# Where layer 1's gate, second shift and second scale are made: on TensorE in its own mixer, or by DVE in layer 0's FFN

### What does this kernel compute?

```python
c_act = jax.nn.silu(c)
for l in range(DEPTH):                       # DEPTH = 2
    ada = c_act @ w_ada[l] + b_ada[l]        # (1, 1024) @ (1024, 6144)
    sh1, sc1, gt1, sh2, sc2, gt2 = [t[:, None, :] for t in jnp.split(ada, 6, axis=-1)]
    u = x * (1.0 + sc1) + sh1
    y = mixer(u, cos, sin, w_in[l], ...)     # attention and a convolution of 31 taps, gated
    x = layer_norm(DN_ALPHA * x + (1.0 + gt1) * y, ln_mix_g[l], ln_mix_b[l])
    u = x * (1.0 + sc2) + sh2
    h = jnp.square(jax.nn.relu(u @ w_up[l])) @ w_down[l]
    x = layer_norm(DN_ALPHA * x + (1.0 + gt2) * h, ln_ffn_g[l], ln_ffn_b[l])
```

### What does the change do?

In layer 1, v = 2, 3 and 4 are no longer made by `mod_rows` and `mod_sum`. Their 24 chunks are transferred and accumulated in layer 0's FFN, together with the 16 chunks of v = 0 and 1: up to six chunks in a step f, each one just after the low part of a weight group, into `ada_rest`, which DVE clears before the FFN. In layer 1's mixer PE makes one sum for each of the three vectors (`rest_sum`). Layer 0's mixer keeps the halves.

```diff
+        NEXT = [(v, k) for k in range(DC) for v in (0, 1)]
+        REST = [(v, k) for k in range(DC) for v in (2, 3, 4)]
+        AHEAD = [[]]
+        for f in range(1, T_FF):
+            n = 3 if f < 5 else 2 if f < 7 else 0
+            taken = sum(map(len, AHEAD))
+            first = sum(v < 2 for step in AHEAD for v, _ in step)
+            AHEAD.append(NEXT[first:first + n] + REST[taken - first:taken - first + (6 if f < 7 else 4) - n])
+        ITEMS = [item for step in AHEAD for item in step]
+        fill_of = {item: Pos(4 * HALVES + i) for i, item in enumerate(ITEMS)}
+        accumulator = lambda v: ada_first[:, v, :] if v < 2 else ada_rest[:, v - 2, :]
...
 SP, layer 1's mixer (all half_bias and half_rows alike):
-                half_bias(0)
-                half_rows(0)
+                if l == 0:
+                    half_bias(0)
+                    half_rows(0)
...
 SP, FFN:
+                def ahead(f, i):
+                    if l < LAYERS - 1 and i < len(AHEAD[f]):
+                        v, k = AHEAD[f][i]
+                        n = fill_of[v, k]
+                        ada_fill(n, Pos(n.k // 2), l + 1, k, 1, slice(v * D, (v + 1) * D), D)
+
                 def up(f, pos):
                     for g in range(4):
+                        if f > 1:
+                            ahead(f - 1, 4 + g)
                         weights(pos + g, w_up, g * KG * P, ...)
 
                 def down(f, pos):
                     for t in range(2):
                         for g in range(2):
+                            if f + 1 < T_FF:
+                                ahead(f + 1, 2 * t + g)
                             weights(pos + (2 * t + g), w_down, ...)
...
                 for f in range(T_FF - 1):
-                    if l < LAYERS - 1:
-                        next_first(f + 1)
                     up(f + 1, Pos(at + 4, (l, G1), (f, 8)))
+                    if f == 0 and l < LAYERS - 1:
+                        sp.wait_ge(rest_zero, 1)
+                        for v in range(3):
+                            sp.dma_start(ada_rest[0:1, v, :], dr["b_ada"][l + 1:l + 2, (2 + v) * D:(3 + v) * D]).then_inc(rest_b_in, 16)
                     gate2_rows(f + 1)
                     down(f, Pos(at + 8, (l, G1), (f, 8)))
...
 DVE, ahead of the FFN and in it:
+                if l < LAYERS - 1:
+                    dve.memset(ada_rest[:, 0:3, :], 0.0)
+                    dve.drain().then_inc(rest_zero, 1)
...
+                def ahead(f, i):
+                    if l == LAYERS - 1 or i >= len(AHEAD[f]):
+                        return
+                    v, k = AHEAD[f][i]
+                    n = fill_of[v, k]
+                    if k == 0:
+                        dve.wait_ge(*((next_b_in, 32) if v < 2 else (rest_b_in, 48)))
+                    dve.wait_ge(ada_in[n.slot(4)], ...)
+                    dve.drain()
+                    dve.scalar_tensor_tensor(accumulator(v), ada_raw[:, n.slot(4), :], c_act[:, k:k + 1], accumulator(v),
+                                             ALU.mult, ALU.add).then_inc(ada_used[n.slot(2)], 1)
...
 DVE, hidden(f), the second four groups of a step:
-                        split(after)
+                        for g in range(4):
+                            split(after + g, 1)
+                            ahead(f, 4 + g)
...
-                    if l < LAYERS - 1:
-                        if 0 < f < T_FF - 1:
-                            next_chunk(f + 1)
...
 DVE, the first four groups of step f:
                     for g in range(0, 4, 2):
-                        split(Pos(at + g, (l, G1), (f, 8)), 2)
-                        if f == 1 and l < LAYERS - 1:
-                            next_chunk(g // 2)
+                        for h in range(g, g + 2):
+                            split(Pos(at + h, (l, G1), (f, 8)), 1)
+                            ahead(f, h)
...
 PE, the mixer (mod_rows(1), mod_sum(0), mod_sum(1) alike; in layer 1 rest_sum(0..2) in their places):
+                def rest_sum(v, banks):
+                    pe.wait_ge(rest_done, 1)
+                    if v == 2:
+                        pe.wait_ge(ada_taken, layer(l, 0, SUMS).count(3))
+                    sum_rows(banks, ada_rest[:, v, :], True)
+
-                mod_rows(0)
+                if l == 0:
+                    mod_rows(0)
+                else:
+                    rest_sum(0, acc[0:2])
...
 PE, each head pair:
-                    mod_rows(2 + t)
+                    if l == 0:
+                        mod_rows(2 + t)
...
-                        mod_sum(2 + t, acc[1])
+                        if l == 0:
+                            mod_sum(2 + t, acc[1])
```

More of the change, by code:

```diff
@@ L536, in first_block @@
         passed = sem("passed")
+        rest_zero, rest_b_in, rest_done = sem("rest_zero"), sem("rest_b_in"), sem("rest_done")
         ada_summed, ada_taken = sem("ada_summed"), sem("ada_taken")
@@ L556, in first_block @@
         HALVES = 2 + PAIRS
-        SUMS, FILLS, BIASES = HALVES + 3, 4 * HALVES + 2 * DC, HALVES + 1
+        SUMS, FILLS, BIASES = HALVES + 3, 4 * HALVES + 5 * DC, HALVES + 1
+        NEXT = [(v, k) for k in range(DC) for v in (0, 1)]
[7 more added lines that the diff above has]
+        ITEMS = [item for step in AHEAD for item in step]
+        assert sorted(ITEMS) == sorted(NEXT + REST)
+        fill_of = {item: Pos(4 * HALVES + i) for i, item in enumerate(ITEMS)}
+        accumulator = lambda v: ada_first[:, v, :] if v < 2 else ada_rest[:, v - 2, :]
         def layer(r, const, per):
@@ L626, in sync @@
                     sp.wait_ge(first_acc_done, 2)
-                half_bias(0)
-                half_rows(0)
+                    half_bias(0)
+                    half_rows(0)
                 for t in range(2, 4):
                     in_tile(IN_ORDER[t], layer(l, 4 * t, G1))
-                half_rows(1)
+                if l == 0:
+                    half_rows(1)
                 in_tile(IN_ORDER[4], layer(l, 16, G1))
-                half_bias(1)
+                if l == 0:
+                    half_bias(1)
                 in_tile(5, layer(l, 20, G1))
@@ L636, in sync @@
                     in_tile(6 + t, layer(l, 24 + 4 * t, G1))
-                    half_bias(2 + t)
-                    half_rows(2 + t)
+                    if l == 0:
+                        half_bias(2 + t)
+                        half_rows(2 + t)
                 at = G_IN
@@ L643, in sync @@
                         at += 1
-                    if at == G_IN + G_HALF:
+                    if l == 0 and at == G_IN + G_HALF:
                         half_bias(HALVES - 1)
                         half_rows(HALVES - 1)
+                def ahead(f, i):
[3 more added lines that the diff above has]
+                        ada_fill(n, Pos(n.k // 2), l + 1, k, 1, slice(v * D, (v + 1) * D), D)
                 def up(f, pos):
                     for g in range(4):
+                        if f > 1:
+                            ahead(f - 1, 4 + g)
                         weights(pos + g, w_up, g * KG * P, bass.ds(f * NT, NT) if not isinstance(f, int)
@@ L662, in gate2_rows @@
                     sp.dma_start(gate2_raw[n.slot(2)], ada_chunks(l, k, 1, slice(5 * D, 6 * D)).rearrange("p a n -> p (a n)")).then_inc(gate2_in[n.slot(2)], 16)
[L664 to L668, removed]
                 up(0, layer(l, at, G1))
@@ L676, in sync @@
                     sp.dma_start(mix_g[:, :], dr["ln_mix_g_2"][0:1, :].to_broadcast([P, D])).then_inc(mix_in, 16)
-                ada_bias(layer(l, HALVES, SUMS), l, slice(5 * D, 6 * D), ada_b[0:1, :])
-                if l < LAYERS - 1:
-                    next_first(0)
+                ada_bias(layer(l, HALVES if l == 0 else 3, SUMS), l, slice(5 * D, 6 * D), ada_b[0:1, :])
                 sp.wait_ge(merged, layer(l, 3, 4).count(1))
@@ L793, in scalar @@
                 split(layer(l, 11, G1), 1)
-                part_take(0)
+                if l == 0:
+                    part_take(0)
+                else:
+                    ada_take(layer(l, 0, SUMS), ada_rest[:, 0, :], acc[0:2])
                 hpad_take(0, l)
@@ L801, in scalar @@
                 split(layer(l, 13, G1), 1)
-                ada_take(layer(l, 0, SUMS), ada_rest[:, 0, 0:NT], acc[2:3])
+                if l == 0:
+                    ada_take(layer(l, 0, SUMS), ada_rest[:, 0, 0:NT], acc[2:3])
+                else:
+                    ada_take(layer(l, 1, SUMS), ada_rest[:, 1, :], acc[2:4])
                 split(layer(l, 14, G1), 1)
@@ L809, in scalar @@
                 split(layer(l, 19, G1), 1)
-                part_take(1)
+                if l == 0:
+                    part_take(1)
                 split(layer(l, 20, G1), 2)
-                ada_take(layer(l, 1, SUMS), ada_rest[:, 0, NT:D], acc[3:4])
+                if l == 0:
+                    ada_take(layer(l, 1, SUMS), ada_rest[:, 0, NT:D], acc[3:4])
+                else:
```

(47 more changed lines are left out.)

### Where does the old version spend its time?

How to read it: one execution, slowest core, us unless ns; L and a number is a source line. 1 busy time by engine, 2 the same in 40 slices (tenths; PEclk the granted TensorE clock), 3 DMA queues, 4 the chain that set the end, 5 groups by cost and what they waited for, 6 DMA issues and landing times.

```text
span 1813.6 us, 26735 instructions
## 1 busy us (share of the span) xinstructions
PE 1755.5 (97%) x9254; PEld 1450.9 (80%) x9254; DVE 1275.5 (70%) x1973; ACT 891.5 (49%) x1530; POOL 57.3 (3%) x111
## 2 busy tenths in 40 slices
PE   8999999998999999998999999999999999999998
PEld 3776778996766779987998977788889989778886
DVE  5788887667788885568557987655555588865555
ACT  1456434443455444444556664544455667544443
POOL 0000010000000000002000000000000000000000
PEclk9999999999999999999999999999999999999999
DMA  8866568774866566663665444555646645345553
GB/s 300 267 213 218 162 216 301 253 230 133 264 220 209 185 210 209 209 190 110 210 215 156 131 142 141 174 185 184 190 153 200 215 131 160 117 155 182 184 186 126
DMA packets 216040, 346.29 MB, mean 191 GB/s; under 512 B 19611, under 2 KB 113353, under 8 KB 215673
## 3 DMA queue, kind: packets, MB, share of 16 engines
q1 hardware_dynamic: 213448, 338.89, 58.3%
q0 software_dynamic: 1632, 5.39, 1.0%
q10 hardware_dynamic: 850, 0.54, 0.1%
HBM read 343.69 MB, written 1.07 MB: 190 GB/s over the span
## 4 chain that ended last, share of the span: by engine, by line
issue 79%; PE 12%; DVE 4%; DVEq 1%; POOLq 1%; POOL 1%; ACT 0%; DMA 0%; SPq 0%; ACTq 0%
PE acc L150 2%; PE acc L148 2%; PE acc L149 2%; PE prod L223 1%; PE prod L225 1%; PE prod L224 1%; DVE w_lo L134 1%; DVEq L937 1%; PE prod L148 1%; DVE proj L938 1%; PE prod L150 1%; PE prod L149 1%; PE turn L262 0%; DVE x_res L938 0%; DVE x_res L936 0%
## 5 line engine op out<-in xcount | busy, mean ns | idle before, releaser
L134 DVE TENSOR_TENSOR w_lo<-w_raw,w_hi 128x1024 fp32r<-128x1024 f32 (+2 forms) x584 | 643.7, 1122 | 308.6 <-ACT w_hi L128 302.9
L128 ACT CAST w_hi<-w_raw 128x1024 fp32r<-128x1024 f32 (+2 forms) x584 | 557.9, 968 | 406.6 <-PE acc L150 186.3
L148 PE MATMUL prod<-w_hi,hT_hi 128*128 128x512 f32 (+2 forms) x880 | 319.8, 363 | 4.7 <-ACT proj_b L1949 3.6
L150 PE MATMUL prod<-w_hi,hT_lo 128*128 128x512 f32 (+2 forms) x880 | 313.0, 356 | 0.0
L149 PE MATMUL prod<-w_lo,hT_hi 128*128 128x512 f32 (+2 forms) x880 | 312.3, 355 | 0.0
L148 PEld LDWEIGHTS prod<-w_hi,hT_hi 128*128 128x128 f32 x880 | 166.3, 189 | 25.0 <-DVE gates L2202 5.9
L150 PEld LDWEIGHTS prod<-w_hi,hT_lo 128*128 128x128 f32 x880 | 166.3, 189 | 15.4
L149 PEld LDWEIGHTS prod<-w_lo,hT_hi 128*128 128x128 f32 x880 | 166.8, 189 | 14.6
L223 PE MATMUL prod<-uT_hi,w_hi 128*128 128x256 f32 x448 | 127.1, 284 | 1.6 <-DVE w_lo L134 1.1
L148 PE MATMUL prod<-w_hi,uT_hi 128*128 128x512 f32 x304 | 124.6, 410 | 2.7 <-DVE uT_lo L301 1.3
L224 PE MATMUL prod<-uT_lo,w_hi 128*128 128x256 f32 x448 | 126.4, 282 | 0.0
(11 more groups left out here) (349 smaller groups left out, 2836.6 us busy)
## 6 DMA issues: line engine op xcount, KB each, us to landing
w_raw<-in_w_in_dram SPq DMA_DIRECT2D x72, 512.0 KB, 3.8
ada_raw<-in_w_ada_dram SPq DMA_DIRECT2D x68, 512.0 KB, 6.7
w_raw<-in_w_in_dram SPq DMA_DIRECT2D x192, 172.0 KB, 2.4
w_raw<-in_w_up_dram SPq DMA_DIRECT2D x64, 512.0 KB, 4.4
w_raw<-in_w_down_dram SPq DMA_DIRECT2D x64, 512.0 KB, 4.5
w_raw<-in_w_gate_dram SPq DMA_DIRECT2D x128, 192.0 KB, 2.6
w_raw<-in_w_ffn_gate_dram SPq DMA_DIRECT2D x88, 256.0 KB, 3.6
w_raw<-in_w_ffn_up_dram SPq DMA_DIRECT2D x88, 256.0 KB, 4.3
```

The lines of the kernel that those rows point to most:

```text
L128: act.copy(self.hi[:, s, 0:cols], self.raw[:, s, 0:cols]).then_inc(self.hi_done, 1)
L134: dve.tensor_tensor(self.lo[:, s, 0:cols], self.raw[:, s, 0:cols], self.hi[:, s, 0:cols].bitcast(F32), ALU.subtract).then_inc(self.lo_done, 1)
L148: pe.matmul(out, a_hi, w_hi, start=first and c == 0, stop=False)
L150: mm = pe.matmul(out, a_lo, w_hi, start=False, stop=last and c == chunks - 1)
```

### What were the times without the change?

| | us |
|---|---|
| median of 3 runs | 1815.71 |
| the runs | 1816.09, 1815.71, 1811.08 |
| span of the profiled execution | 1813.6 |
| PE busy | 1755.5 (97%) |
| DVE busy | 1275.5 (70%) |
| ACT busy | 891.5 (49%) |
| share of the 16 DMA engines taken by the main queue | 58.3% |

### What was expected?

The prediction took TensorE as the bound around the change, with DVE close behind. From 1815.7 us it took 7.5 us of gain and added 4.5 us of price, about 1812.5; it predicted 1812 us, 1802 to 1823 eight times in ten.

### What happened to the run time?

About level: a run takes 0.35% more time than it did.

The kernel is slower: 1817.45 us median of 6 runs (1816.31 to 1821.47), beside 1812.94 us of the kernel before in 6 runs; ratio 1.0035, 95% interval 1.0024 to 1.0046. The two medians stand 4.5 us apart, and 0.35% is 6.3 us. In 45 further runs beside the experiments the kernel before has medians of 1811.55 and 1811.73 us, which puts the difference at 5.8. The loss is thus some 4.5 to 6 us.

A forecast was written before the change was run, and what follows sets the result against it.

The forecast's parts named there:

- a gain of 7 to 8 us in layer 1's head pairs: Layer 1's four head pairs: TensorE sheds quadrant products and pick sums, each pair shrinking until it meets DVE; 7 to 8 us gained.
- a price of 4 to 5 us in layer 0's FFN: Layer 0's FFN: 0.5 us a step for added chunks, plus 1.5 us for clearing three rows; 4 to 5 us lost.
- the way to a slower kernel: Full DVE and queue lengthen six FFN steps by 2 us each, taps limit the pairs' gain to 4 us: 1824 us; slower 0.23.
- 11 us, by the prediction's count: TensorE in layer 1's mixer: 16.3 us of products and pick sums removed, 5.1 us of sums added, 11 us gained.
- clearing of three rows: Ahead of layer 0's FFN, on DVE: clearing the three accumulator rows was to cost 1.5 us.
- The price in the FFN: Layer 0's FFN, six steps: DVE comes level with TensorE and the queue needs 366 GB/s, costing 0.5 us a step.

### Why was the prediction wrong?

The prediction was 1812 us, a shade faster than the 1815.7 us that then stood for the kernel before, by a gain of 7 to 8 us in layer 1's head pairs and a price of 4 to 5 us in layer 0's FFN. Measured were 1817.45 us and a ratio of 1.0035: slower by some 4.5 to 6 us. The time lies within the stated 1802 to 1823 us, but partly by luck: the base was itself 3 to 4 us too high (in six runs the kernel before took 1812.94 us, in 45 others 1811.6), and the change went the other way. Of the way to a slower kernel that it named, one half came, DVE's taps kept the pairs from shrinking; the other, steps of the FFN longer by 2 us each, did not.

The step that failed is the gain. It said that TensorE is the bound in the pairs, being busy for 39.92 of 40 us, and that a pair of some 18 us could shrink until it met DVE at 35 of 40. A pair is 18.8 us long on the mean, and DVE's own chain already set that: three pairs took 56.39 us before and 56.38 after, with DVE busy for 50.08 us of them both times, although TensorE's busy time in them fell from 55.23 to 50.56 us. DVE's missing 6.3 us are no slack that a faster TensorE could close. They are short gaps between its own instructions and one wait of about 1 us in each pair for ACT, which itself waits for DVE. With six taps left out of each pair, the three pairs fell to 50.61 us in the changed kernel and to 52.57 us in the old one. With the saving alone, and nothing added in the FFN, the kernel took 1813.67 us, ratio 1.0008 (0.9998 to 1.0018). That is the main cause: the change takes 11 us, by the prediction's count, from an engine that was not the one to wait for, so there was no gain to set against its costs. The largest of these is the clearing of three rows on DVE, 3.0 of the 4.5 to 6 us.

The 39.92 us misled because they are a busy time. The old kernel did the same TensorE work in 52.57 us instead of 56.39 once DVE had six taps fewer in a pair, so at least 3.8 us of the three pairs were not needed by TensorE. The Trainium skill, page "Perfetto Trace Analysis", section "Identifying the Most-Contended Engine", says that matmul busy time is not a good measure of how close TensorE is to its roofline, because matmuls are pipelined, and sends the reader to the share of the weight loads among others. This trace agrees: weight loads were busy for 29.36 of the 40 us, less than DVE's 35.01.

The price in the FFN was put at 3 us for six steps in which DVE and the queue come level with TensorE. They did come level (DVE 38.16 of 40 us, the queue 376 GB/s), and it cost nothing: TensorE was busy for all of the 80 us from 300 to 380, and the FFN was 1.4 us shorter, in the kernel with the 24 chunks (166.00 us) and in the one without them (166.08), against 167.38 before. The old kernel's queue put two chunks ahead of a step's weights, and in one step ACT waited 8.28 us for such a weight group and TensorE 1.07 us behind it; with one chunk between two weight groups that wait is gone.

The clearing of three rows was put at 1.5 us and took 3.08: 2.62 us for the instruction itself and the rest in gaps about it, at a place where nothing hides it. This term was mis-sized. Without the clearing, and without the bias that goes with it, the kernel took 1814.42 us, ratio 1.0015 (1.0005 to 1.0024), so more than half of the loss is the clearing.

What the prediction did not have is TensorE's clock. Relieved of the products, TensorE was busy for 32.92 us of the 40 from 540 to 580, and from 578 to 588 us its granted clock is 0.52, where the old kernel has 1.00. The end of the last pair and the turn of the convolution's rows took 16.81 us instead of 14.21. With products put back that nobody reads, the clock stayed at 1.00 and the stretch took 14.19 us. The Trainium skill, page "TensorE: Matmul & The Clock Gate", section "Part 1: The HAM clock gate (the "warmup" mystery)", says that the clock is throttled by default and that activity releases it. The trace agrees with the direction: the idler engine has the lower level, and four records of products that took 0.66 us took 1.13.

Open is the part of the loss beyond the clearing, some 0.15%. The trace shows the 2.60 us at the end of the pairs less the 1.4 us of the FFN, and the savings alone, which have both, took 0.08% more than the kernel before, an interval that reaches zero. But the products put back, which mended the pairs' end, left the time at 1.0041 (1.0027 to 1.0055), and together with no clearing at 1.0014 (1.0004 to 1.0024). In those profiles the second block, the same code, is 2 to 4 us longer than in the changed kernel's. So it is shown that the clock costs the stretch 2.6 us, and not shown that it costs the kernel as much.

### What carries over to other kernels?

Before work is taken from an engine, measure the period of the stage from one instruction to the same one in the next turn, on each engine, and see whose instructions follow one another through it. An engine that shows 100% busy can be following another one that shows 88%, as TensorE and DVE did here, if the gaps of the other lie in its own chain of dependences. Leaving out a little of each engine's work in turn shows which of them sets the pace, at the price of one run each. And what a change needs ahead of its work, here a clearing of rows, is priced where it stands: at that place DVE's work lay on the path, the stretch grew by 3.08 us, and leaving the clearing out gave 3.0 us back.

### What did the runs show of the hardware that was not expected?

The queue moved 376 GB/s over 40 us in layer 0's FFN, and TensorE, fed by it, was busy for all 40.

TensorE's clock fell to the lower level for some 10 us (0.52 from 578 to 588 us) while DVE was busy for 7.11 of them, and it did so in all three kernels without the products in layer 1's pairs that kept all taps. With the products put back it stayed at 1.00 there in one profile and was 0.96 from 580 to 620 us in another.

Clearing 128x3072 f32 on DVE took 2.62 us, and the stretch around it grew by 3.08.
